# Attention outputs placed one group later, second attention's heads copied ahead, stage weights loaded earlier, and three reorderings

## The diff under test

- TensorE's body of both attentions is unrolled, and its pieces of projection change: eight for the first attention (four before), six for the second (four before). One piece always lies between the transposes of the heads and the scores.
- In the second attention the outputs of group i-1 are computed as filler inside group i, behind the projection of group i+1. oT has two slots for that. In the first attention the outputs still end their group, but those of groups 5 and 6 go into the last group.
- In the second attention ScalarE copies, and VectorE rotates, the heads of group i+1 within group i.
- The slots for the second attention and for the Gated DeltaNet are loaded as soon as the gate and up units are free (the weights of the outputs, and z, once the down weights are used). The Gated DeltaNet's weights are laid out by head, as rows of 8 KB.
- Gated DeltaNet: on VectorE one tap and one silu move behind the corner's copies; on TensorE the remaining pieces lie ahead of the last corner, and the values are transposed ahead of the state product; ScalarE copies the values ahead of the state. Eight early pieces, not seven.
- Router: the one-hot matrix is made ahead of the counts, and TensorE waits for the counts after the gather.

```diff
@@ -231,7 +231,7 @@
...
-        oT = work.take(2, T)
+        oT = work.take(2, 2, T)
...
@@ -432,7 +432,7 @@
...
-        gd = Stage("gdn", GH, 4, 1, {})
+        gd = Stage("gdn", GH, 3, 1, {})
...
@@ -541,12 +541,21 @@
             def stage(k, g, fronts, fronts_before, per, load_front, load_back):
 
 
-                for j in range(2):
-                    if k:
-                        prev = order[k - 1]
-                        sp.wait_ge(prev.used, prev.before["used"] + prev.n - (prev.n - 1 - j) % 2)
-                    load_front(j, j)
-                    load_back(j, j)
+                if k == 2:
+                    prev = order[k - 1]
+                    for j in (1, 0):
+                        sp.wait_ge(prev.up, prev.before["up"] + 2 * (prev.n - j))
+                        load_front(j, j)
+                    for j in (1, 0):
+                        sp.wait_ge(prev.used, prev.before["used"] + prev.n - j)
+                        load_back(j, j)
+                else:
+                    for j in range(2):
+                        if k:
+                            prev = order[k - 1]
+                            sp.wait_ge(prev.used, prev.before["used"] + prev.n - (prev.n - 1 - j) % 2)
+                        load_front(j, j)
+                        load_back(j, j)
 
                 def later(i, s, _more):
                     sp.wait_ge(fronts, fronts_before + per * (i + 1))
...
 
-            w_in = a["gdn_w_in_2"][0].rearrange("(k p) c -> p k c", p=P)
+            def gunit(i, s, n):
+                sp.dma_start(W[:, s, n * UNIT:(n + 1) * UNIT],
+                             a["gdn_pairs"][bass.ds(i, 1), :, n, :].rearrange("i p n -> p (i n)"))\
+                    .then_inc(gd.front_in[s], 16)
 
             def gfront(i, s):
-                for half, lo in ((0, 0), (1, D)):
-                    sp.dma_start(w_gate(s)[:, :, half * P:(half + 1) * P], w_in[:, :, bass.ds(i * P + lo, P)])\
-                        .then_inc(gd.front_in[s], 16)
-                sp.dma_start(w_up(s), w_in[:, :, bass.ds(i * 256 + 2 * D, 256)]).then_inc(gd.front_in[s], 16)
-                sp.dma_start(w_z(s), w_in[:, :, bass.ds(i * 256 + 4 * D, 256)]).then_inc(gd.front_in[s], 16)
-
-            for j in range(2):
-                sp.wait_ge(ffn[1].used, ffn[1].before["used"] + ffn[1].n - (ffn[1].n - 1 - j) % 2)
-                gfront(j, j)
+                for n in range(3):
+                    gunit(i, s, n)
+
+            for s in (1, 0):
+                last = ffn[1].n - 1 - s
+                sp.wait_ge(ffn[1].up, ffn[1].before["up"] + 2 * (last + 1))
+                gunit(s, s, 0)
+                gunit(s, s, 1)
+            for s in (1, 0):
+                sp.wait_ge(ffn[1].used, ffn[1].before["used"] + ffn[1].n - s)
+                gunit(s, s, 2)
 
             def swap(i):
                 sp.wait_ge(gd.am, 2 * (i + 1))
...
-                    t, half = q // 2, q % 2
                     if q == 0:
...
+                    t, part = (q // 4, q % 4) if l == 0 else (q // 3, q % 3)
+                    tok = slice(t * P, (t + 1) * P)
+                    if l == 0:
...
-                    if q == 3:
+                    if q == pieces - 1:
                         ins.then_inc(g.proj, 1)
 
+                pieces = 8 if l == 0 else 6
+
                 def turn_heads(i, s):
+                    if i:
+                        pe.wait_ge(g.oT_ready, g.before["oT_ready"] + g.pairs * i)
...
+                def output(i, t, f):
+
+                    s = i % 2
+                    if (t, f) == (0, 0):
+                        g.back_loaded(pe, i, s)
+                    pe.wait_ge(g.oT_ready, g.before["oT_ready"] + g.pairs * i + f + 1)
+                    for n in range(2):
+                        ins = pe.matmul(all_acc[2 * t + n], oT[:, s, f, t * P:(t + 1) * P],
+                                        w_o(l, s)[:, f, n * 512:(n + 1) * 512],
+                                        start=False, stop=False, skip_group_check=True)
+                    if i == g.n - 1 and (t, f) == (0, g.pairs - 1):
+                        ins.then_inc(s_acc, 1)
+                    if (t, f) == (1, g.pairs - 1):
+                        ins.then_inc(g.used, 1)
+
+                def outputs(i):
+                    return [(i, t, f) for t in range(TT) for f in range(g.pairs)]
+
+                def body(i):
+
+                    s = i % 2
+                    parts = list(range(pieces))
+                    held = outputs(i - 1) if l and i else []
+
+                    def fill(n):
+                        for _ in range(n):
+                            if parts:
+                                proj(i + 1, 1 - s, parts.pop(0))
+                            elif held:
+                                output(*held.pop(0))
+
                     turn_heads(i, s)
-                    if g.pairs > 1:
-                        fill()
+                    fill(1)
+                    pe.wait_ge(g.qT_ready, g.before["qT_ready"] + i + 1)
+                    pe.wait_ge(g.kT_ready, g.before["kT_ready"] + i + 1)
                     for p in range(g.pairs):
                         m = g.pairs * i + p
-
-                        if p == 0:
-                            pe.wait_ge(g.qT_ready, g.before["qT_ready"] + i + 1)
-                            pe.wait_ge(g.kT_ready, g.before["kT_ready"] + i + 1)
+                        if p:
+                            pe.wait_ge(g.oT_ready, g.before["oT_ready"] + m)
+                        score(p, 2)
+                        if l:
+                            fill(3 if i else 2)
                         else:
-                            pe.wait_ge(g.oT_ready, g.before["oT_ready"] + m)
-
-                        score(p, 2)
-                        for _ in range(3 - g.pairs):
-                            fill()
+                            fill(4)
                         turn_probs(m, 2, PR)
-                        fill()
+                        fill(1)
                         attend(m, s, 2, PT)
-                    while chunks:
-                        fill()
-
-                    pe.wait_ge(g.oT_ready, g.before["oT_ready"] + g.pairs * (i + 1))
-                    if isinstance(i, int) and i == g.n - 2:
-                        return
-                    g.back_loaded(pe, i, s)
-                    output(s, output_parts()).then_inc(g.used, 1)
-
-                def last_body(i, s):
-
-                    before = output_parts()
+                    fill(len(parts) + len(held))
+                    if l == 0 and i < g.n - 3:
+                        for part in outputs(i):
...
+                def last_body(i):
+
+                    s = i % 2
+                    held = outputs(i - 2) + outputs(i - 1) if l == 0 else outputs(i - 1)
+                    for _ in range(2 if l == 0 else 1):
+                        output(*held.pop(0))
                     turn_heads(i, s)
-                    g.back_loaded(pe, i - 1, 1 - s)
-                    if g.pairs > 1:
-                        output(1 - s, before[:1])
-                        before = before[1:]
+                    if l:
+                        output(*held.pop(0))
...
-                    output(1 - s, before).then_inc(g.used, 1)
+                    while held:
+                        output(*held.pop(0))
...
+                    for part in outputs(i):
+                        output(*part)
...
-                in_pairs(pe, g.n, body)
+                for j in range(g.n - 1):
+                    body(j)
+                last_body(g.n - 1)
...
@@ -1115,7 +1137,7 @@
...
-                early = 7
+                early = 8
...
@@ -1214,7 +1236,7 @@
                         ins = pe.matmul(half_col(low, 2, t, v, T), AMs[low, 1, t, v, low], XI[low, 1, t, v, :],
                                         start=True, stop=True)
                     ins.then_inc(gd.g, 1)
-                    fill(1, 1)
+                    fill(len(chunks), 1)
                     pe.wait_ge(gd.yev, 11 * i + 10)
...
@@ -1225,7 +1247,6 @@
                     ins.then_inc(gd.yg, 1)
                     if more:
                         norms(i + 1)
-                        fill(len(chunks), 0)
                     else:
                         mix(1)
...
@@ -1237,6 +1258,7 @@
                     ins.then_inc(gd.r1, 1)
                     if more:
                         decay_sums(i + 1)
+                        turn_values(i + 1)
                     else:
                         mix(2)
 
@@ -1245,9 +1267,7 @@
                         ins = pe.matmul(acc[:, 1, t * T:(t + 1) * T], ktok[:, s, t, :],
                                         vdec[:, t].rearrange("p v c -> p (v c)"), start=True, stop=True)
                     ins.then_inc(gd.s, 1)
-                    if more:
-                        turn_values(i + 1)
-                    else:
+                    if not more:
                         mix(1)
 
```

(116 more changed lines are left out.)

9 lines of the change are left out of this document (1 added, 8 removed).

## What the kernel has to compute

```python
for l in range(2):                       # first block
    h = rmsnorm(x, attn_norm[l])
    if l == 0:                           # 16 heads, causal within 256 tokens
        q, k, v = split(h @ w_qkv_a[l], 3)
        o = softmax(rope(q) @ rope(k).T / 8, causal) @ v
    else:                                # 16 query heads, 4 key/value heads, window 128, sinks
        k, v = split(rmsnorm(x, kv_norm) @ w_kv_b, 2)
        q = h @ w_q_b[0]
        o = softmax_with_sink(rope(q) @ rope(k).T / 8, band) @ v
    x = x + o @ w_o
    x = x + conv_ffn(rmsnorm(x, ffn_norm[l]), w_up[l], conv_w[l], conv_b[l], w_down[l])
x = rmsnorm(x, final_norm)
# second block; gdn: 8 query/key heads, 16 value heads of 128, chunks of 64
qkv, z, ab = split(x @ w_in)             # qkv = silu(conv5(qkv)); q, k normalised
# per chunk: invert (I + tril(beta k k^T decay)), then carry the state over the chunks,
# once forward and once reversed; o = rms(o_fwd + o_bwd) * norm_w * silu(z)
x = layernorm(a * x + o @ w_out)
x = layernorm(a * x + hier_moe(x))       # one group of experts, two experts in it, per token
x = x + sigmoid(x @ pe_w_gate) * (p @ pe_w_proj)
```

## The kernel as it stood

| | before |
|---|---|
| time, median of 3 runs (lowest to highest) | 1546.15 us (1544.44 to 1546.3) |
| time of the profiled execution | 1545.05 us |
| its span | 1543.4 us |
| TensorE matmuls busy | 1454.0 us (94%) |
| TensorE weight loads busy (they overlap matmuls) | 956.8 us (62%) |
| VectorE busy | 565.7 us (37%) |
| ScalarE busy | 369.1 us (24%) |
| mean granted TensorE clock | 0.982 of full speed |
| mean DMA rate | 162 GB/s |

### One profiled run, no edit

The page is one execution under the profiler, slowest core; times in us unless marked ns, Lnnn a source line. Parts: engine busy times, 40 slices in busy tenths (PEclk is TensorE's granted clock), DMA queues, the critical chain, the costliest instruction groups (busy, mean ns, idle before and its releaser), DMA issues.

```text
span 1543.4 us, 24781 instructions
## 1 busy us (share of the span) xinstructions
PE 1454.0 (94%) x9968; PEld 956.8 (62%) x9972; DVE 565.7 (37%) x1247; ACT 369.1 (24%) x850; POOL 112.3 (7%) x127
## 2 busy tenths in 40 slices
PE   6998999999888999999799999999999879999998
PEld 3555777777565677777477887778865544333333
DVE  2233322323233432232346555565552531111123
ACT  3222311111222311111233344333431211111112
POOL 2000000000000000000040222112210100000001
PEclk9999999999999999999899999999999889999999
DMA  8321644443410534553442133311331549999960
GB/s 286 109 109 69 218 147 137 134 153 109 177 69 28 172 129 163 163 163 109 141 118 68 32 97 97 97 50 50 124 124 45 235 193 397 410 420 419 420 270 27
DMA packets 113831, 249.86 MB, mean 162 GB/s; under 512 B 5024, under 2 KB 82976, under 8 KB 101328
## 3 DMA queue, kind: packets, MB, share of 16 engines
q1 hardware_dynamic: 112992, 246.29, 44.4%
q0 software_dynamic: 752, 2.29, 0.5%
HBM read 243.29 MB, written 1.08 MB: 158 GB/s over the span
## 4 chain that ended last, share of the span: by engine, by line
PE 87%; DVE 6%; ACT 2%; DMA 2%; issue 1%; SPq 0%; POOL 0%; DVEq 0%; ACTq 0%
PE wb L943 20%; PE acc L962 10%; PE wb L1065 7%; PE wb L1350 7%; PE wb L789 6%; PE wb L1134 4%; PE wb L1387 4%; PE acc L1373 4%; PE acc L852 3%; PE wb L1070 3%; PE acc L1187 3%; PE acc L1194 2%; PE acc L1464 2%; PE wb L792 1%; PE wb L1334 1%
## 5 line engine op out<-in xcount | busy, mean ns | idle before, releaser
L943 PE MATMUL wb<-hT,W 128*128 128x256 f32 x1408 | 308.0, 379 | 0.6 <-DVE hT L1923 0.6
L943 PEld LDWEIGHTS wb<-hT,W 128*128 128x128 f32 x1408 | 267.4, 190 | 45.1 <-issue 9.6
L962 PE MATMUL acc<-W,work 128*128 128x512 f32 x352 | 154.8, 592 | 2.1 <-DVE work L2030 2.1
L1065 PE MATMUL wb<-hT,W 128*128 128x256 f32 x512 | 128.6, 395 | 6.2 <-DMA W<-in_gdn_w_in_dram 6.2
L1587 ACT ACTIVATE work<-work,cols 128x256 f32<-128x256 f32 x88 | 48.1, 594 | 308.2 <-DVE work L2010 308.2
L962 PEld LDWEIGHTS acc<-W,work 128*128 128x128 f32 x352 | 66.7, 190 | 78.4 <-issue 77.3
L1350 PE MATMUL wb<-W,work 128*64 128x512 f32 x512 | 112.7, 592 | 0.0
L1065 PEld LDWEIGHTS wb<-hT,W 128*128 128x128 f32 x512 | 94.4, 194 | 20.1 <-DMA W<-in_gdn_w_in_dram 6.6
L789 PE MATMUL wb<-W,hT 128*128 128x384 f32 x256 | 90.9, 506 | 11.3 <-DMA W<-in_att_heads_dram 11.3
L2010 DVE TENSOR_TENSOR work<-wb,work 128x512 f32<-128x512 f32 x44 | 30.4, 692 | 178.3 <-PE wb L943 168.1
L1350 PEld LDWEIGHTS wb<-W,work 128*64 128x64 f32 x512 | 37.1, 137 | 72.0 <-issue 71.9
(11 more groups left out here) (360 smaller groups left out, 2017.7 us busy)
## 6 DMA issues: line engine op xcount, KB each, us to landing
W<-in_experts_gate_up_dram SPq DMA_DIRECT2D x64, 1024.0 KB, 11.7
W<-in_w_up_dram SPq DMA_DIRECT2D x44, 1024.0 KB, 7.6
W<-in_w_down_dram SPq DMA_DIRECT2D x22, 1024.0 KB, 5.0
W<-in_att_heads_dram SPq DMA_DIRECT2D x36, 512.0 KB, 6.4
W<-in_gdn_w_in_dram SPq DMA_DIRECT2D x16, 1024.0 KB, 9.6
wide<-in_experts_down_dram SPq DMA_DIRECT2D x16, 1024.0 KB, 12.4
work<-in_experts_down_dram SPq DMA_DIRECT2D x16, 1024.0 KB, 12.6
W<-in_gdn_w_in_dram SPq DMA_DIRECT2D x16, 512.0 KB, 5.2
```

The lines of the kernel that those rows point to most:

```text
L943: ins = pe.matmul(wb[:, bank, half * T:(half + 1) * T], w[:, kt, f * P:(f + 1) * P], hT[:, kt, :], start=kt == 0, stop=kt == KT - 1)
L962: ins = pe.matmul(all_acc[2 * t + n], aT[:, s, f, t * P:(t + 1) * P], w_down(s)[:, f, n * 512:(n + 1) * 512], start=False, stop=False, ski ...
L1065: ins = pe.matmul(wb[:, tile // 2, tile % 2 * T:(tile % 2 + 1) * T], w[:, k, tile % 2 * P:(tile % 2 + 1) * P], hT[:, k, :], start=k == 0, ...
```

## A guess before measuring

TensorE, busy for 94% of the span, was taken as the bound, leaving only idle time to win: 9 + 4 + 8 + 0 + 1 = 22 us, so 1546 - 22 = 1524 us, between 1517 and 1535 us.

## Measured

Faster: a run takes 1.0% less time than it did.

The changed kernel takes 1530.1 us (median of four runs, 1527.95 to 1531.58), the kernel before 1545.86 us (median of four here). The ratio is 0.9899, with a 95% interval of 0.9886 to 0.9911. That is 15.8 us faster, where 22 us were forecast. The profiled execution took 1529.23 us, and its span is 1527.4 us.

The account below looks back on a forecast made before the run.

Parts of the forecast that it names:

- The loads, forecast at 9 us: Starts of second attention and Gated DeltaNet: weights loaded during the stage before save 3.7 of 3.9 and 5 of 6.2 us.
- The first attention, forecast at 4 us: A projection piece before the scores covers q and k waits, 4.9 us over eight groups; some given back, 4 us net.
- The second attention, forecast at 8 us: Heads copied ahead and outputs as filler cover 5.2 us for probabilities, half of 8.2 for rotated heads, and small waits.
- The Gated DeltaNet behind its start, forecast at 0: Earlier corner copy removes 3.6 us; state-copy waits grow some 0.5 us a head, corner output waited for anew: net 0.
- The router, forecast at up to 1 us: Router: a gain of at most 1 us.
- The strongest way to the other side: Gated DeltaNet: values turned early wait for VectorE's gating, 4 us in seven heads, 28 us, 1552 us; chance of slower 0.03.

## Review

### Why the prediction had the right direction, and why the gain was smaller

The kernel became 15.8 us faster (16.0 us in the traces), and the forecast was 22 us. TensorE bounds the kernel, so what counts is its waits and the clock it is granted: half (1.2 GHz, the slow clock below) or full. The main cause of the gain is that the weights of two stages, the second attention and the Gated DeltaNet, are now loaded while the stage before still multiplies. With the loads of the change alone, in the old order of compute, the kernel took 1534.05 us beside 1546.36 us, which is 12.3 us. In the traces of the full change the two starts account for 12.4 of the 16.0 us. Most of the second start's share is the early issue: with that load issued late again, and only the wider rows kept, the start was 6.8 us longer in the profile and the kernel took 1534.27 us. The main cause of what is missing is a new wait of 7.8 us in the second attention, which with the slow clock behind it cost 10.3 us. When it was taken away, by a new order of the loads in the queue of SyncE, the engine that issues them one after the other, the kernel took 1517.0 us. Part of the nearness of 15.8 to 22 is luck: the new wait was not foreseen, and neither were 3.2 us that the faster starts gave back in clock, and the two work against each other.

- **The loads, forecast at 9 us: the waits right, the clock behind them left out.** The stretch before the second attention became 3.0 us shorter (3.7 forecast; TensorE now waits 0.9 us there for VectorE's normalised input), that before the Gated DeltaNet 6.2 us (5 forecast, as the normalised input might have ended last; no wait for it appears). Not counted was the clock. The first 16 projections behind each wait ran slow: 5.41 us in the second attention and 5.17 us in the Gated DeltaNet, and both take 3.69 us now. That is 1.7 and 1.5 us more.
- **The first attention, forecast at 4 us: right.** A piece of projection ahead of the scores was to cover the waits for q and k. They fell from 4.9 to 0.6 us, and the stage became 4.6 us shorter; in other profiles of the same code it was 4 to 6 us shorter.
- **The second attention, forecast at 8 us: this step failed.** The stage became 0.7 us longer. The prediction expected heads copied ahead and outputs as filler to pay in waits covered, and put nothing for what a later output holds up. But a delayed output also delays the sign that its weights have been used. SyncE waits for that sign before it loads the next output weights, and the loads of the projection weights (the heads) of the last group stand behind this wait in the same queue. They were issued at 455.6 us, when TensorE had 0.6 us of work left, and TensorE stood from 456.2 to 464.0 us. With the outputs back in their own group and the queue untouched, the heads were issued at 435.3 us and that wait was gone, but the filler with it, and the stage took 120.3 us.
- **What those 8 us were made of.** The prediction said that heads copied ahead and outputs as filler would cover the waits for probabilities (5.2 us), about half of the 8.2 us of waits for rotated heads, and small waits; these terms come to 9.3 us or more as named, not to 8. With the loads of heads ahead of those of output weights in the queue the stage takes 110.2 us, 9.5 us less than before, but not by that covering alone. In this stage the waits for probabilities fell only from 5.2 to 3.7 us, one of 1.9 us being new in the last group, those for rotated heads from 4.3 to 2.9 us, and small ones by 2.4 us: 5.3 us of waits. Another 1.7 us are the clock at the start. The rest is in part the clock at other places; some 1 us of it is not accounted for. The 7.8 us left without the start are near the forecast, but by other terms; against the kernel with the loads alone, whose stage takes 116.9 us, the order of compute is worth 6.7 us.
- **The Gated DeltaNet behind its start, forecast at 0: right.** Beside the 1.5 us of clock at its start it became 0.8 us shorter, which is within the 1.7 us by which two profiles of the same code differ (455.2 and 453.5 us). The wait of 3.6 us before the last corner went, as forecast, and the wait for the state copy grew from 1.8 to 4.8 us, as forecast (0.43 us a head, 0.5 forecast). The new wait for the corner's output, which was forecast too, came to 0.6 us of idle time in all.
- **The router, forecast at up to 1 us: TensorE's wait ahead of the gather fell from 3.8 to 2.9 us.** The stretch from the router to the end became 0.9 us shorter; profiles of the same code differ by 1.2 us there, so the stretch alone does not show it. Another reading there misleads: the wait for the combination weights is 9.2 us before and 7.1 us after, which looks like 2.1 us gained. But the router's 32 matmuls in front of it took 4.6 us before and 7.0 us after, at the slow clock (0.84 granted from 1226 to 1231 us before, 0.50 from 1211 to 1218 us after), and the two together 13.8 us before and 14.2 us after. Nothing was gained there.
- **The strongest way to the other side** was that transposing the values ahead of the state product would cost some 4 us in each of seven heads. No such wait appears; the state product now waits for nothing, where it waited 1.3 us in all before.

The sum in the traces is 12.4 (loads) + 4.6 (first attention) + 7.8 (what the second attention gained beside its start once the new wait was gone, from the trace with the heads ahead in the queue) - 10.3 (the new wait and its clock) + 0.8 (Gated DeltaNet) + 0.9 (router and end) - 0.3 (start of the kernel) = 15.9 us. No run takes the edits in the first attention, the Gated DeltaNet or the router by themselves; what is said of them is read from these traces.

The router's pair of readings, first before and then after:

```profile
1226.70 4.61 PE L1308 MATMUL acc<-wr,hT 128*128 128x36 f32 x32 [0.16 <-DVE hT L2062]
1240.52 0.61 PE L1315 MATMUL acc<-cst,comb 128*32 128x128 f32 x2 [9.21 <-DVE comb L2358]
```

```profile
1211.44 7.04 PE L1328 MATMUL acc<-wr,hT 128*128 128x36 f32 x32
1225.61 0.61 PE L1335 MATMUL acc<-cst,comb 128*32 128x128 f32 x2 [7.13 <-DVE comb L2408]
```

### What to carry to other kernels

When work is moved to a later place as filler, look up who waits for its end: a queue that issues loads in program order, each behind its own wait, passes the delay on to every load behind it, also to those whose slot is free. Give the load that TensorE needs first the earlier place in the queue, and let the one that waits for a late consumer stand last. And price a wait of TensorE with what follows it: a wait of 7.8 us cost 10.3 us here, and a load that ended a wait 2.4 us sooner, without being issued earlier, gave back only 0.9 us.

### What the runs showed of the hardware that was not expected

- The granted clock of TensorE also fell without one long wait: with the second attention's outputs back in their own group, after 3 us in which it was busy for 0.71 us, with single gaps of 2.64 and 0.74 us, it was 0.50 to 0.53, and 16 matmuls took 9.40 instead of 7.13 us. In the kernel before it was 0.50 from 496 to 502 us, around the end of a gap of 2.78 us. A shorter stop was not always followed by it: behind the same two gaps at the end of the Gated DeltaNet (1.2 and 0.7 us) the next 16 matmuls took 7.13 us in the profiles of two kernels and 8.83 us in those of two others, with the same code there.
- The spread between executions goes with the clock. The four runs with the loads alone had spans of 1534.8, 1532.7, 1531.8 and 1528.2 us at mean granted clocks of 0.984, 0.985, 0.987 and 0.989, while all seven of the kernel before lay at 0.982, between 1543.6 and 1545.8 us.
- A wait that ends with another engine's chain hides slow matmuls in front of it: in the router 2.4 us of slower matmuls shortened the wait by 2.1 us, and the two together took 14.2 us, where they took 13.8.
